# Span sums split by head pair and shared with GpSimd, masked copies replaced by multiply and add, in a gated linear attention

**Trace summary.** How to read it: one execution, slowest core, us unless ns; L and a number is a source line. 1 busy time by engine, 2 the same in 40 slices (tenths; PEclk the granted TensorE clock), 3 DMA queues, 4 the chain that set the end, 5 groups by cost and what they waited for, 6 DMA issues and landing times.

```text
span 2690.0 us, 30806 instructions
## 1 busy us (share of the span) xinstructions
PE 2604.4 (97%) x12976; PEld 2069.3 (77%) x12976; DVE 1287.8 (48%) x1985; ACT 819.3 (30%) x1176; POOL 221.3 (8%) x176
## 2 busy tenths in 40 slices
PE   7999999999999999999999999999999999999998
PEld 6888888888756765888887786787788678686666
DVE  5565433436334754667656523422332242476562
ACT  3212111124333253322224413122222312245663
POOL 0000000011110000000000011110210011110001
PEclk9999999999999899999999999999999999999999
DMA  7244333312101102355442110110021011011010
GB/s 280 90 145 151 126 141 114 122 63 77 57 32 55 40 24 78 129 184 180 158 158 75 52 47 24 55 63 32 31 80 48 16 63 63 32 64 63 32 47 33
DMA packets 45594, 223.55 MB, mean 83 GB/s; under 512 B 4704, under 2 KB 6928, under 8 KB 31120
## 3 DMA queue, kind: packets, MB, share of 16 engines
q1 hardware_dynamic: 43200, 213.93, 22.5%
q10 hardware_dynamic: 2256, 7.65, 0.8%
HBM read 219.46 MB, written 2.10 MB: 82 GB/s over the span
## 4 chain that ended last, share of the span: by engine, by line
PE 86%; DVE 7%; ACT 4%; issue 2%; POOL 1%; DMA 1%; SPq 0%; POOLq 0%; DVEq 0%; ACTq 0%
PE ps L425 41%; PE ps L422 12%; PE ps L1340 7%; PE ps L400 3%; PE ps L3171 3%; PE ps L2719 3%; PE ps L1063 1%; PE ps L3379 1%; ACT wh L365 1%; DVE wl L372 1%; PE ps L3283 1%; PE ps L2537 1%; PE ps L703 1%; PE ps L3403 1%; PE ps L451 1%
## 5 line engine op out<-in xcount | busy, mean ns | idle before, releaser
L372 DVE TENSOR_TENSOR wl<-stage,wh 128x2048 fp32r<-128x2048 f32 (+2 forms) x158 | 328.4, 2079 | 636.4 <-ACT wh L365 636.1
L425 PE MATMUL ps<-hl,wh 128*128 128x512 f32 x1184 | 469.4, 396 | 0.0
L425 PE MATMUL ps<-hh,wh 128*128 128x512 f32 x1184 | 468.8, 396 | 0.0
L425 PE MATMUL ps<-hh,wl 128*128 128x512 f32 x1184 | 467.2, 395 | 0.0
L365 ACT ACTIVATE wh<-stage 128x2048 fp32r<-128x2048 f32 (+2 forms) x158 | 269.3, 1705 | 530.3 <-PE ps L425 388.8
L425 PEld LDWEIGHTS ps<-hh,wl 128*128 128x128 f32 x1184 | 223.5, 189 | 52.7
L425 PEld LDWEIGHTS ps<-hh,wh 128*128 128x128 f32 x1184 | 223.5, 189 | 51.3 <-issue 1.2
L425 PEld LDWEIGHTS ps<-hl,wh 128*128 128x128 f32 x1184 | 223.6, 189 | 50.4 <-issue 1.2
L422 PE MATMUL ps<-hh,wh 128*128 128x256 f32 x720 | 204.0, 283 | 4.0 <-DVE r_tb L1470 2.8
L623 DVE CUSTOM_DVE_ANT_0 left<-direct,cond_rows,vecs 128x1024 bf16<-128x1024 f32 x168 | 207.0, 1280 | 0.0
L422 PE MATMUL ps<-hh,wl 128*128 128x256 f32 x720 | 204.3, 284 | 0.0
(11 more groups left out here) (562 smaller groups left out, 4599.9 us busy)
## 6 DMA issues: line engine op xcount, KB each, us to landing
stage<-wts SPq DMA_DIRECT2D x108, 1024.0 KB, 4.8
direct<-wts SPq DMA_DIRECT2D x104, 512.0 KB, 4.1
stage<-wts SPq DMA_DIRECT2D x24, 768.0 KB, 4.3
stage<-wts SPq DMA_DIRECT2D x26, 512.0 KB, 3.3
first<-wts SPq DMA_DIRECT2D x16, 512.0 KB, 11.2
cond_rows<-conds ACTq DMA_DIRECT2D x2, 1024.0 KB, 6.7
x<-xin SPq DMA_DIRECT2D x1, 2048.0 KB, 16.4
out<-x SPq DMA_DIRECT2D x4, 512.0 KB, 2.8
```

Source lines behind the costliest of these rows:

```text
L372: dve.tensor_tensor(wl[m % 2][:, 0:w], stage[m % 2][:, 0:w], wh[m % 2][:, 0:w].bitcast(F32), SUB).then_inc(*w_low.up(m))
L425: i = pe.matmul(bank[b[f]][:, :], w[:, k, cols], s[:, k, LAT], start=st, stop=en, skip_group_check=True)
```

**Timings so far.**

| what | value |
|---|---|
| median of 3 runs | 2691.83 us (2685.67 to 2696.81) |
| the profiled execution's own time | 2691.83 us |
| its span | 2690.0 us |
| mean granted TensorE clock | 0.984 |
| TensorE (PE) busy | 2604.4 us, 97% |
| VectorE (DVE) busy | 1287.8 us, 48% |
| ScalarE (ACT) busy | 819.3 us, 30% |
| GpSimd (POOL) busy | 221.3 us, 8% |

**Reference program.**

```python
def gla_chunked(q, k, v, g, s0):
    tri = jnp.tril(jnp.ones((c, c), dtype=bool))
    def step(s, xs):
        qc, kc, vc, gc = xs
        b = jnp.cumsum(gc, axis=-2)
        rel = b[:, :, :, None, :] - b[:, :, None, :, :]
        rel = jnp.exp(jnp.where(tri[:, :, None], rel, -jnp.inf))
        scores = jnp.einsum('bhid,bhjd,bhijd->bhij', qc, kc, rel)
        o = jnp.einsum('bhij,bhje->bhie', scores, vc) + jnp.einsum('bhid,bhde->bhie', qc * jnp.exp(b), s)
        ...
```

**Change tried.** The adds of the suffix sums Sf and Sb move to GpSimd (`spans_pool`). All four span adds and the four exponentials of a level are cut in two by head pair, so eight of each. The masked copy into Wd becomes a multiply of the bank by the mask into one of two new buffers and an add of that buffer to Wd; the adds of heads 0 and 2 are on VectorE, those of heads 1 and 3 on GpSimd (`within_pool`). The waits follow: a prefix add waits for the suffix add of its half, and TensorE's wait for a bank is now on the multiply.

```diff
--- before.py
+++ after.py
@@ -1682,6 +1682,7 @@
     lev_place, lev_source, gc = constants_at(69632, "lev")
     Wd = G_("Wd", [128, 4, 4, 128], 73728)
     wtmp = [G_(f"w{i}", [128, T], 73728 + 3072 * i) for i in range(2)]
+    tms = [at(f"g_tm{i}", [128, 512], F32, MVA + 2048 * i) for i in range(2)]
     zs = [Pf[:, 0, :], Pf[:, 1, :], Pb[:, 0, :], Pb[:, 1, :]]
     ws = [wtmp[0][:, :], wtmp[1][:, :], Sf[:, 0, :], Sf[:, 1, :]]
     o2 = HREG + 32768
@@ -1718,9 +1719,12 @@
     pairs_own_out = signal("pairs_own_out")
     span_exp = signal("span_exp")
     span_key = signal("span_key")
-    span_sum = signal("span_sum")
+    span_prefix = signal("span_prefix")
+    span_suffix = signal("span_suffix")
     level = signal("level")
     level_masked = signal("level_masked")
+    level_added = signal("level_added")
+    level_added_pool = signal("level_added_pool")
     far = signal("far")
     far_out = signal("far_out")
     own_out = signal("own_out")
@@ -1790,38 +1794,52 @@
             act.wait_ge(*gemm.at(w_in(GG + 256)))
         elif s:
             act.wait_ge(*level.at(s - 1, 3))
-        for n, t, side, dst in (("Sf", Sf, 0, EKl), ("Sb", Sb, 1, EKr), ("Pf", Pf, 1, EQr), ("Pb", Pb, 0, EQl)):
-            if s == 0:
-                act.wait_ge(*(zeroed.at(n) if n in ("Sf", "Sb") else gate_log.at(3)))
-            else:
-                act.wait_ge(*span_sum.at(s - 1, n))
-            act.activation(dst, halves(t, m, C, T)[side], ACT.Exp, scale=1.0 / 16).then_inc(*span_exp.up(s, n))
+        for hp in range(2):
+            for n, t, side, dst in (("Sf", Sf, 0, EKl), ("Sb", Sb, 1, EKr), ("Pf", Pf, 1, EQr), ("Pb", Pb, 0, EQl)):
+                if s == 0:
+                    act.wait_ge(*(zeroed.at(n) if n in ("Sf", "Sb") else gate_log.at(3)))
+                else:
+                    act.wait_ge(*(span_suffix if n in ("Sf", "Sb") else span_prefix).at(s - 1, n, hp))
+                act.activation(dst[:, hp], halves(t, m, C, T)[side][:, hp], ACT.Exp, scale=1.0 / 16).then_inc(*span_exp.up(s, n, hp))
+
+    def spans_pool(pool, s):
+
+        m = 1 << s
+        lo = 0 if s < 8 else C
+        pfl, pfr = halves(Pf, m, lo, T)
+        pbl, pbr = halves(Pb, m, lo, T)
+        sfl, _ = halves(Sf, m, lo, T)
+        _, sbr = halves(Sb, m, lo, T)
+        shp = [128, (T - lo) // (2 * m), m]
+        for hp in range(2):
+            for n, P_, dst, src in (("Sf", "Pf", sfl, pfr[:, hp, :, m - 1:m]), ("Sb", "Pb", sbr, pbl[:, hp, :, 0:1])):
+                if s:
+                    pool.wait_ge(*span_suffix.at(s - 1, n, hp))
+                    pool.wait_ge(*span_prefix.at(s - 1, P_, hp))
+                else:
+                    pool.wait_ge(*zeroed.at(n))
+                pool.wait_ge(*span_exp.at(s, n, hp))
+                pool.tensor_tensor(dst[:, hp], dst[:, hp], src.broadcast_to(shp), ADD).then_inc(*span_suffix.up(s, n, hp))
 
     def spans_dve(dve, s):
-
 
         m = 1 << s
         EQ_, EK_ = spots[s // 8]
         lo = 0 if s < 8 else C
         pfl, pfr = halves(Pf, m, lo, T)
         pbl, pbr = halves(Pb, m, lo, T)
-        sfl, _ = halves(Sf, m, lo, T)
-        _, sbr = halves(Sb, m, lo, T)
-        shp = [128, 2, (T - lo) // (2 * m), m]
+        shp = [128, (T - lo) // (2 * m), m]
         if s == 0:
             dve.wait_ge(*k_out.at(2))
-        dve.wait_ge(*span_exp.at(s, "Pb"))
+        dve.wait_ge(*span_exp.at(s, "Pb", 1))
         dve.tensor_tensor(EK_[:, :, :], EK_[:, :, :], kk[:, :, LAT], MUL).then_inc(*span_key.up(s, 0))
         dve.tensor_tensor(EQ_[:, :, :], EQ_[:, :, :], q[:, :, :], MUL).then_inc(*span_key.up(s))
-
-        for n, P_, dst, src in (("Sf", "Pf", sfl, pfr[:, :, :, m - 1:m]), ("Sb", "Pb", sbr, pbl[:, :, :, 0:1]),
-                                ("Pf", "Pf", pfr, pfl[:, :, :, m - 1:m]), ("Pb", "Pb", pbl, pbr[:, :, :, 0:1])):
-            if s:
-                dve.wait_ge(*span_sum.at(s - 1, n))
-                dve.wait_ge(*span_sum.at(s - 1, P_))
-            if n == P_:
-                dve.wait_ge(*span_sum.at(s, "S" + n[1]))
-            dve.tensor_tensor(dst, dst, src.broadcast_to(shp), ADD).then_inc(*span_sum.up(s, n))
+        for hp in range(2):
+            for n, S_, dst, src in (("Pf", "Sf", pfr, pfl[:, hp, :, m - 1:m]), ("Pb", "Sb", pbl, pbr[:, hp, :, 0:1])):
+                if s:
+                    dve.wait_ge(*span_prefix.at(s - 1, n, hp))
+                dve.wait_ge(*span_suffix.at(s, S_, hp))
+                dve.tensor_tensor(dst[:, hp], dst[:, hp], src.broadcast_to(shp), ADD).then_inc(*span_prefix.up(s, n, hp))
 
     def within_pe(pe, s):
         pe.wait_ge(*span_key.at(s))
@@ -1836,11 +1854,26 @@
 
     def within_dve(dve, s):
 
-        msk = gc["lev"][:, 128 * (s + 1):128 * (s + 2)].bitcast(mybir.dt.uint32).unsqueeze(1).broadcast_to([128, 4, 128])
+        msk = gc["lev"][:, 128 * (s + 1):128 * (s + 2)].unsqueeze(1).broadcast_to([128, 4, 128])
         for h in range(4):
+            bb, tm = 6 + h % 2, tms[h % 2]
             dve.wait_ge(*level.at(s, h))
-            dve.wait_ge(*(level_masked.at(s - 1, h) if s else pairs_own_out.at(h)))
-            dve.copy_predicated(Wd[:, h, :, :], msk, tiles_of(bank[6 + h % 2][:, :])).then_inc(*level_masked.up(s, h))
+            if h % 2 and (s or h > 1):
+                dve.wait_ge(*level_added_pool.at(*((s, 1) if h == 3 else (s - 1, 3))))
+            elif s or h:
+                dve.wait_ge(*level_added.last())
+            dve.tensor_tensor(tiles_of(tm[:, :]), tiles_of(bank[bb][:, :]), msk, MUL).then_inc(*level_masked.up(s, h))
+            if h % 2 == 0:
+                dve.wait_ge(*level_masked.last())
+                dve.wait_ge(*(level_added.at(s - 1, h) if s else pairs_own_out.at(h)))
+                dve.tensor_tensor(Wd[:, h, :, :], Wd[:, h, :, :], tiles_of(tm[:, :]), ADD).then_inc(*level_added.up(s, h))
+
+    def within_pool(pool, s):
+        for h in (1, 3):
+            if s:
+                pool.wait_ge(*level_added_pool.at(s - 1, h))
+            pool.wait_ge(*level_masked.at(s, h))
+            pool.tensor_tensor(Wd[:, h, :, :], Wd[:, h, :, :], tiles_of(tms[1][:, :]), ADD).then_inc(*level_added_pool.up(s, h))
 
     def log_gates_pe(pe, m):
         if m < 2:
@@ -2076,7 +2109,7 @@
             for n, (jt, it) in enumerate(FAR):
                 act.activation(W[:, h, jt, 128 * it:128 * it + 128], bank[h][:, 128 * n:128 * n + 128], ACT.Copy).then_inc(*far_out.up(7, h))
         for h in range(4):
-            act.wait_ge(*level_masked.at(6, h))
+            act.wait_ge(*(level_added_pool if h % 2 else level_added).at(6, h))
             for jt in range(4):
                 act.activation(W[:, h, jt, 128 * jt:128 * jt + 128], Wd[:, h, jt, :], ACT.Copy).then_inc(*far_out.up("own", h))
         for h in range(4):
@@ -2085,10 +2118,10 @@
                 act.activation(W[:, h, 2 * half:2 * half + 2, 256 - 256 * half:512 - 256 * half],
                                bank[2 * (h % 2) + half][:, :].rearrange("p (j n) -> p j n", j=2), ACT.Copy).then_inc(*far_out.up(8, h, half))
         for d, S_, n in ((0, Sf, "Sf"), (1, Sb, "Sb")):
-            act.wait_ge(*span_sum.at(8, n))
+            act.wait_ge(*span_suffix.at(8, n, 1))
             act.activation(kx[:, d, :, :], S_[:, :, CTX], ACT.Exp, scale=1.0 / 16).then_inc(*key_exp.up(d))
         for d, P_, n in ((0, Pf, "Pf"), (1, Pb, "Pb")):
-            act.wait_ge(*span_sum.at(8, n))
+            act.wait_ge(*span_prefix.at(8, n, 1))
             act.activation(qs[d][:, :, :], P_[:, :, LAT], ACT.Exp, scale=1.0 / 16).then_inc(*query_exp.up(d))
         for d in range(2):
             act.wait_ge(*key_turned.at(d))
@@ -2170,6 +2203,13 @@
         pool.wait_ge(*gate_log.at(3))
         pool.memset(Sf[:, :, :], 0.0).then_inc(*zeroed.up("Sf"))
         pool.memset(Sb[:, :, :], 0.0).then_inc(*zeroed.up("Sb"))
+        spans_pool(pool, 0)
+        for s in range(7):
+            if s == 0:
+                pool.wait_ge(*pairs_own_out.at(3))
+            within_pool(pool, s)
+            spans_pool(pool, s + 1)
+        spans_pool(pool, 8)
         for d in range(2):
             pool.wait_ge(*query_exp.at(d))
             pool.tensor_tensor(qs[d][:, :, :], qs[d][:, :, :], q[:, :, :], MUL).then_inc(*query_decayed.up(d))
```

**Outcome.** Run time went up by 0.72%.

| | before | after |
|---|---|---|
| median | 2691.83 us (2685.67 to 2696.81, 5 runs) | 2710.91 us (2707.55 to 2713.09, 5 runs) |
| ratio | | 1.0072 (95% interval 1.0053 to 1.0090) |
| span of the profiled execution | 2690.0 us | 2708.3 us |

What follows compares the result with a forecast made beforehand. TensorE was taken to bound the stage of seven span levels. Gains of 3.9 us on VectorE against 2.8 us lost at the banks, plus possible low-clock stretches, gave -1 to -5 us in 2692: predicted 2690 us, range 2681 to 2702.

Steps and rivals of the forecast that it cites:

- The step on the second bank: Masked copy as multiply and add: second multiply ends 0.7 us later, TensorE loses 0.4 us in seven levels, 2.8 us.
- stretches at the low clock: In the stage's sum: whether such stretches go sets the gain within -1 to -5 us, at an estimated 2 us each.
- The step on the adds that leave VectorE: Span adds: VectorE free 1.6 us earlier, 1.3 us after longer exponentials, at three late levels, 3.9 us gained in all.
- The price of GpSimd: GpSimd's adds per level: 0.8 us per half span add, 1.05 us per 512 columns, 5.3 us, fitting 9.4 us between levels.
- The adverse case: GpSimd at twice the price, 10.6 us per level: every level waits 3 us at low clock, about 2717 us; slower 0.08.

**Why the prediction was wrong.**

**The main cause.** VectorE's add to Wd stands between the multiplies that empty the two score banks, so that TensorE gets the second bank 0.7 us later and stops once more, and behind that stop its clock falls from 2.4 to 1.2 GHz. With both multiplies ahead of the add, and the instructions and GpSimd's part left as they are, the kernel takes 2697.23 us against 2696.99 us for the kernel before on that chip (ratio 1.0008, 0.9991 to 1.0024); with the masked copy restored it takes 2693.63 against 2695.02 us (0.9993, 0.9981 to 1.0005). Either way the 1.0072 is gone. The mean granted clock of the stage tells the same: 0.92 before, 0.83 after the change, 0.91 with both multiplies first; by an estimate from these traces 12.6 of the 14.1 us that the stage lost are time at the lower clock. In the trace of the changed kernel three levels that nothing else disturbs (3, 5 and 6) lose 2.28 us each: 0.68 us in the level (4.42 us for 3.74 us), and about 1.6 us behind it, where most of eight matmuls start 0.43 us apart instead of 0.23 us, at the 1.2 GHz level. These three make 6.8 of the 14.1 us that the stage lost; the steps from level 1 to 2 and from 4 to 5 make 7.8 us, and the step from 0 to 1 gave 1.0 us back. The 7.8 us are mostly clock as well: at level 1 a stop of 1.71 us (0.26 us before) is followed by sixteen score matmuls in 3.40 us instead of 1.76 us, and at level 4 they take 3.40 us although the stop, 1.35 us, is no longer than before (1.46 us).

**The step on the second bank: the mechanism was right, the price was not.** The prediction said that the second multiply ends 0.7 us later and that the fourth head costs TensorE 0.4 us per level, 2.8 us in all. The 0.7 us is in the rows, and it costs the level 0.68 us, not 0.4 us (the second multiply starts 0.61 us behind the add, where the second copy started right behind the first). But the step that failed is the clock in that term: the sum had stretches at the low clock only as something the change could take away, at 2 us each, and none that the second stop could bring. The change added them: behind all seven of the levels 0 to 6, where the kernel before has them behind two. The kernel before, with nothing but an extra add of 0.69 us behind the masked copies of heads 0 and 2, shows the term by itself: three steps grow by 2.4 us each and the kernel by 0.27% (0.14 to 0.40%). "TensorE: Matmul & The Clock Gate" of the Trainium skill, in its section on PSUM-queue depth-cycling, describes a kernel in which short stops between groups of matmuls that cycle through PSUM banks make the clock swing between its two levels. The trace agrees at levels 3, 5 and 6: 0.40 us of stops in a level, a mean of 0.90 instead of 1.00 granted from there to the next.

**The step on the adds that leave VectorE: it fell.** The prediction counted 1.6 us less on VectorE per level, 1.3 us after longer exponentials, 3.9 us in three levels. VectorE's chain from the first exponential to the last prefix add, between levels 1 and 2, grew from 8.1 to 9.6 us instead. An add of GpSimd and an instruction of VectorE with two inputs in SBUF take turns: half adds of 0.55 us became 1.35 us, multiplies of 1.22 us became 2.02 us, and their ends follow the ends of GpSimd's rows. That it is not the wait for results was shown in the kernel before with four more adds per level on GpSimd that no other engine waits for: VectorE's rows grew in the same way (1.22 to 1.85 us, 0.95 to 1.58 us), and the kernel by 0.23% (0.09 to 0.36%). "SBUF — State Buffer" of the Trainium skill, section "Who interferes with whom", states this: a VectorE instruction with two SBUF inputs contends with a GpSimd instruction that reads SBUF, and the port pair that the two engines share is an exclusive lock. The rows agree; the multiplies that read a bank and the mask stay at 0.69 us beside GpSimd.

**But the exclusion alone is not the loss.** With the masked copy restored and the suffix adds still on GpSimd, the rows take turns as well and the time is that of the kernel before. There GpSimd starts its adds 0.6 us after the first exponential, in time that VectorE spends waiting for ScalarE; in the changed kernel its add to Wd for head 3 comes first, it starts at 2.1 us, and its adds meet VectorE's multiplies and prefix adds. Nor is the meeting of the two engines enough: with both multiplies ahead of the add GpSimd starts at 2.4 us and VectorE's chain takes 9.9 us, and the time is that of the kernel before to within 0.24%. And the second stop alone is not the whole loss either: with the suffix adds back on VectorE and the add left between the multiplies the kernel takes 2701.12 us (1.0020, 1.0005 to 1.0035). So the two parts of the change work together: the multiply-and-add form delays the second bank, and it pushes GpSimd's adds into VectorE's way. The traces show it in the levels behind which matmuls run at the low clock: two of seven before, four with GpSimd beside VectorE and both multiplies first, five with the second stop and no suffix adds on GpSimd, all seven with both.

**The price of GpSimd** was taken as 0.8 us for 384 columns and 1.05 us for 512, from a row of 1571 ns that was read as one of 768 columns. That row is a mean over two shapes, 14 instructions of 768 columns at 1850 ns and 14 of 512 at 1293 ns. Started back to back without VectorE, 384 columns take 1.14 us in rows of one or two columns, 0.97 us in rows of four, 0.87 us in rows of eight; 512 columns take 1.25 us. Beside VectorE a half add takes 1.8 to 2.2 us. The adverse case that the prediction named, twice the price on short rows, came near the measured time (2717 against 2710.9 us). It had the low clock in every level, which came, and GpSimd's six adds took 8.8 us between levels 1 and 2, nearer to its 10.6 us than to the 5.3 us of the sum. But it got there by a wait of some 3 us in every level, while TensorE's waits for the banks stayed at 6.4 us in all, so that the nearness of the two times is in part luck.

**What stays open.** The delay alone (0.27%) and the extra adds alone (0.23%) add up to less than the 0.72% of the change; how the rest divides between the two working together and what lies outside the stage (4.1 of 18.3 us between the two profiled executions, less than two executions can differ there) was not settled. Nor is it shown why the clock falls behind some stops and not behind others, as at level 4.

**What to carry to other kernels.**

Between two instructions that give PSUM banks back to TensorE put nothing that can stand behind both: here turning the order of VectorE's multiplies and add gave back all of the loss that could be measured. When a term of the sum is a short stop of TensorE, look at the matmuls behind it as well as at the stop: here 0.7 us in the level brought 1.6 us of half clock. And before work is moved from VectorE to GpSimd, look at what VectorE does in those microseconds: with two SBUF inputs on both sides the adds that left VectorE came back here as longer VectorE instructions (a chain of 9.6 us for 8.1 us), and cost little only where GpSimd did half of them while VectorE was waiting (8.4 us).

**What the runs showed of the hardware.**

An instruction that is shut out by the other engine is counted as busy: VectorE's busy time rose by 16.7 us while its work fell (by some 5 us, an estimate from the durations that its instructions have without GpSimd beside them), and no wait shows it. A stop of the same length does not always bring the low clock: with the delay alone, two stops of 0.26 and 0.20 us were followed by matmuls at half rate at levels 3, 5 and 6, and not at levels 1 and 4; before the change a wait of 1.48 us at level 2 was followed by such matmuls and one of 1.46 us at level 4 by none.
